# A hybrid decoder step on one core: small transposes and the first tile's router move between and into TensorE's projections

## The chip, the cores and the metric

The kernel runs on one core of one Trainium2 chip. The metric is the device time of one execution in microseconds (us); the kernel before has a median of 1369.7 us over three runs (1369.53 to 1372.69). Timelines count from the start of the profiled span.

## What is computed

One decoder layer for a prompt of 2048 tokens and for 8 sample sequences of 8 tokens, width 1024. Cut to what matters:

```python
u = x * (1.0 + sc1) + sh1
proj = u @ w_in                                   # 1024 x 1536: pool input, recurrent input, gate
y_pool, new_pool = _pool_mixer(p, pool_buf, ...)  # causal window means of 2, 4, 8, 16 rows, then w_pool
xc, new_conv = _causal_conv(xr, conv_buf, ...)    # 4 taps
h_seq, h_last = _rg_lru(xc, h0, ...)              # gated linear recurrence over the tokens
y_lru = h_seq * jax.nn.gelu(gr)
mix = jnp.concatenate([y_pool, y_lru], axis=-1) @ w_out
x = _layer_norm(ALPHA * x + (1.0 + g1) * mix, ln1_g, ln1_b)
u2 = x * (1.0 + sc2) + sh2
y_moe = _hier_moe(u2, ...)                        # top-1 of 4 groups, top-2 of 4 experts in it
x = _layer_norm(ALPHA * x + (1.0 + g2) * y_moe, ln2_g, ln2_b)
```

The layer also returns new states: the last 15 pool rows, the last 3 conv rows and the last recurrent state, for the prompt and for each sample sequence.

## The kernel before, in words

Five engines run programs written out by hand: TensorE (`pe`), VectorE (`dve`), ScalarE (`act`), GpSimd (`pool`) and SyncE (`sp`), which issues nearly all transfers. Each runs its instructions in the order in which they are written; semaphores named in `S[...]` tie them together. So an instruction that waits holds everything behind it on its engine, SP's issues too.

A product in float32 is made of three matmuls of rounded parts (`split_product`, lines 1537 to 1539): high by high, high by low and low by high. The high part is a ScalarE copy, the low part a subtraction on GpSimd or VectorE.

*Chunks.* The prompt goes through the first half in eight chunks of 256 tokens (`NCH`). In each, `mixers` runs 12 projections of 24 matmuls with 256 columns into banks 2 and 3 in turn; ScalarE evacuates each (`proj_evac`), VectorE makes the convolution, the pooling sums and the recurrence, and GpSimd the gate products. Before a chunk, `turn_chunk` turns its input: 16 transposes, recorded at line 1484. Seven chunks run in a loop. Then, before the last one, TensorE turns the sample states in three groups of four transposes into bank 7 (`state_rows` 0 to 2, line 1627), ScalarE copies each group to SBUF (line 822), and each group waits for the copy before it. SP loads one quarter of `w_out` and stores the states after the third copy.

*Between the halves.* While the last chunk runs, `w_out` is split: ScalarE makes its high parts (`out_hi`, line 760), GpSimd four low parts (line 618) and VectorE four. The chunks' results go through `yT_d` in DRAM and come back tile by tile.

*Tiles.* The second half has 17 tiles of 128 tokens. `out_proj(t)` is 2 halves (h) of 8 steps (k) of three matmuls with 512 columns, 48 in all, into two of banks 0 to 3. VectorE's `ln(t)` norms the result and makes `u2`. `turn_u2(t)` turns `u2` in two groups of four transposes into banks 4 and 5 (line 1484), ScalarE copies them (`u2T_evac`, line 833), and `router(t)` makes 20 logits with 8 matmuls into bank 6 (line 1673), which VectorE adds up (line 1211, `router_out`). From tile 3 on, `turn_u2(t - 2)` stands before step (h, k) = (1, 3) of `out_proj(t)` and `router(t - 2)` before (1, 7). Tile 0 has no such place: after `out_proj(2)` come the prompt's states (`state_rows` 3 and 4, and one transpose at line 1701), then `turn_u2(0)`, `router(0)`, and only then `out_proj(3)`. ScalarE makes the square root of each norm (`deviation`, line 838) and the high part of a tile's `yT` (`split_y`, line 767), in one queue with the copies of the states.

Behind the tiles come the choice of experts, the gathers, 48 slots of expert work and the last norm.

Of the kernel before, what the change touches and what calls it, by code (L numbers as in the profile page):

```python
# [5 lines left out]
P = 128  # L6
D = 1024
KD = D // P
# [81 lines left out]
def build(nc, A):  # L90
    with ExitStack() as ctx:
# [604 lines left out]
        def _(act):  # L696
# [20 lines left out]
            def chunk(i, last=False):  # L717

                for m in range(2 * NG):
                    j = m % NG  # L720
                    act.wait_ge(S["proj_ready"], 12 * i + m + 1)

                    if m < NG:
                        act.wait_ge(S["xr_free"], NG * i - NG + j + 1)
                        dst = xr_buf[:, j, CB:CB + C]
                    else:
                        act.wait_ge(S["p_free"], NG * i - NG + j + 1)
                        dst = p_buf[:, j, PB:PB + C]
                    act.activation(dst, bank[2 + m % 2][:, 0:C], ACT.Identity, bias=proj_b[:, m:m + 1]).then_inc(S["proj_evac"], 1)  # L729
                    if last and m >= NG:  # L730
                        out_hi(m - NG, 16 * 4, "w_out_in")
                gates(i, C)
                for j in range(NG):
                    act.wait_ge(S["proj_ready"], 12 * i + 2 * NG + j + 1)
                    act.wait_ge(S["ylru_ready"], NG * i - NG + j + 1)
                    act.activation(gel[:, j, :], bank[2 + j % 2][:, 0:C], ACT.Gelu_apprx_tanh,
                                   bias=proj_b[:, 2 * NG + j:2 * NG + j + 1]).then_inc(S["proj_evac"], 1)
                    if j == 0:
                        act.wait_ge(S["y_stored"], 16 * TPC * i - 16 * TPC + 16)
                    else:  # L740
# [12 lines left out]
                roots(i, C)  # L753
# [66 lines left out]
            def state_rows(n, dst, rows, cols):  # L820
                act.wait_ge(S["out_mm"], n + 1)
                act.activation(dst[0:rows, 0:cols], bank[7][0:rows, 0:cols], ACT.Copy).then_inc(S["out_evac"], 1)


            for n, (dst, rows, cols) in enumerate(((row_a, NS, DH), (row_b, NS, DH), (row_c, DEC_B, DH))):
                state_rows(n, dst, rows, cols)
            chunk(NCH, last=True)


# [10 lines left out]
            split_y(2, 0, 2)  # L840
            deviation(0, 0)
            split_y(3, 1, 2)
            deviation(1, 1)

            for n, (dst, rows, cols) in enumerate(((row_d, PB, DH), (row_e, CB, DH), (hP, NG, P))):
                state_rows(3 + n, dst, rows, cols)
            with act.Fori(1, NT // 2 - 1) as j:
                for b in range(2):
                    u2T_evac(2 * j + b - 2)
                    split_y(2 * j + b + 2, b, j + 2)  # L850
                    deviation(2 * j + b, b)
# [629 lines left out]
        def _(pe):  # L1481
# [86 lines left out]

                return NG + order if order < NG else order - NG if order < 2 * NG else order

            def mixers(i, turn_next):
                for order in range(3 * NG):
                    if order == 2 * NG:
                        gates(i, (0, 1), C)
                    if order == 2 * NG + 1:
                        gates(i, (2, 3), C)
                    pe.wait_ge(S["proj_evac"], 12 * i + order - 1)
                    project(i, column(order), order, C, KD * (i - 1) if order == 0 else None)
                    if order > 2 * NG:
                        pool_group(i, order - 2 * NG - 1, C)  # L1580
                pool_group(i, NG - 1, C)
                if turn_next is not None:
                    turn_next()
# [44 lines left out]
                last.then_inc(S["out_mm"], 1)  # L1628


            pe.wait_ge(S["prj_copied"], 1)
            pe.wait_ge(S["uT_lo_ok"], KD * NCH)
            state_rows(0, lambda g: prj_s[:, g, :], NS)
            state_rows(1, lambda g: prj_s[:, NG + g, :], NS)
            state_rows(2, lambda g: h0_s[:, g, :], DEC_B)
            pe.wait_ge(S["out_evac"], 3)
            mixers(NCH, None)


            def out_proj(t, b, n=P, first=False, turn_before=None, route_before=None, count_before=None):  # L1640
                pe.wait_ge(S["yT_lo_ok"], t + 1)
                if not first:

                    pe.wait_ge(S["mix_used"], t - 1)
                for h in range(2):
                    for k in range(KD):
                        if turn_before is not None and h == 1 and k == 3:

                            turn_before()
                        if count_before is not None and h == 0 and k == 5:  # L1650
                            count_before()
                        if route_before is not None and h == 1 and k == 7:
                            route_before()
                        cols = slice(512 * h, 512 * h + 512)
                        last = split_product(bank[2 * b + h][0:n, :], yT_hi[b][:, k, 0:n], yT_lo[b][:, k, 0:n],
                                             w_out_hi[:, k, cols], w_out_lo[:, k, cols], k == 0, k == KD - 1)
                last.then_inc(S["mix_ready"], 1)
# [34 lines left out]
                                     start=start, stop=not start)  # L1692
                last.then_inc(S["cnt_mm"], 1)

            out_proj(2, 0)
            pe.wait_ge(S["ylru_ready"], NG * NCH + NG)
            pe.wait_ge(S["pool_evac"], NG * NCH + NG)
            state_rows(3, lambda g: p_buf[:, g, 0:PB], PB)
            state_rows(4, lambda g: xr_buf[:, g, 0:CB], CB)
            pe.wait_ge(S["out_evac"], 5)  # L1700
            pe.transpose(bank[7][0:NG, 0:P], h_last[:], ident[:]).then_inc(S["out_mm"], 1)
            pe.wait_ge(S["rt_in"], 64)
            turn_u2(0, 0, first=True)
            router(0, first=True)
            for t in range(3, NT):
                out_proj(t, t % 2, P if t < NT - 1 else NS, turn_before=lambda: turn_u2(t - 2, t % 2),
                         route_before=lambda: router(t - 2),
                         count_before=(lambda: count(COUNT_IN.index(t))) if t in COUNT_IN else None)
            turn_u2(NT - 2, 1)
            router(NT - 2)  # L1710
            turn_u2(NT - 1, 0, NS)
# [136 lines left out]
```

## Time and profile before

| | |
|---|---|
| three runs, median | 1369.7 us |
| the profiled execution | 1373.8 us, span 1372.0 us, mean granted TensorE clock 0.949 |
| PE busy | 1246.8 us (91%) |
| DVE busy | 932.1 us (68%) |
| ACT busy | 503.2 us (37%) |
| POOL busy | 358.5 us (26%) |
| chain that ended last | PE 63%, DVE 22%, issue 5%, ACT 4%, DMA 3% |

PE is TensorE's matmuls, DVE is VectorE, ACT is ScalarE, POOL is GpSimd and SPq is SP's queue of transfers. The chunks take the span from about 160 to 524 us, the tiles from 526 to about 790. The chain of waits is followed back from the last instruction; an engine's idle time counts only where it lies on that chain. An idle time in square brackets stands before the instruction of its row, with what ended it. A matmul's duration overlaps the next one's start, so that matmuls are read by the distance of their starts.

### The profile page before, as it was taken

To read this page: it belongs to the slowest core of one execution; us is meant where nothing else is said; L and a number is where in the kernel's file an instruction comes from. 1 tells how busy PE (TensorE), PEld (TensorE's weight loads), DVE (VectorE), ACT (ScalarE), POOL (GpSimd) and SP (SyncE) were. 2 spreads that over 40 slices of the span, in tenths; PEclk is the share of its full clock that TensorE was granted. 3 is DMA by queue.
4 is the path that set the end of the run, shared out by engine and by line. 5 is a ranking of instruction groups with operands and counts; after the bars stand their busy time and mean duration, and the time that the engine had idled before them with its cause. 6 is when DMAs were issued, how large, how long until landed. Compare 5 with 4: busy or idle time off the path is not lost.

```text
span 1372.0 us, 23166 instructions
## 1 busy us (share of the span) xinstructions
PE 1246.8 (91%) x6695; PEld 979.1 (71%) x6696; DVE 932.1 (68%) x1827; ACT 503.2 (37%) x936; POOL 358.5 (26%) x439
## 2 busy tenths in 40 slices
PE   7796899999999898999999729999999999999596
PEld 1122599999999797788877528888888888888342
DVE  1005559888989898889899986555666556523188
ACT  1010444355344543111111123454555455422175
POOL 0004022122212253121121023443445445532100
PEclk9897899999999999999999859999999999999798
DMA  8992010222202535434334367878998898874673
GB/s 264 388 340 73 1 39 23 69 92 92 81 11 92 187 110 175 153 123 164 143 123 131 114 223 238 226 196 214 275 269 231 243 266 245 243 181 87 186 289 146
DMA packets 119241, 231.36 MB, mean 169 GB/s; under 512 B 11413, under 2 KB 70041, under 8 KB 119157
## 3 DMA queue, kind: packets, MB, share of 16 engines
q1 hardware_dynamic: 105375, 180.50, 38.2%
q0 software_dynamic: 13824, 50.34, 16.0%
q8 instruction: 22, 0.36, 0.1%
q14 instruction: 20, 0.16, 0.0%
HBM read 161.49 MB, written 69.97 MB: 169 GB/s over the span
## 4 chain that ended last, share of the span: by engine, by line
PE 63%; DVE 22%; issue 5%; ACT 4%; DMA 3%; SPq 1%; POOL 1%; DVEq 1%; ACTq 0%; POOLq 0%
PE bank L1537 16%; PE bank L1539 16%; PE bank L1538 16%; PE bank L1484 5%; PE bank L1511 5%; DVE arena L1184 2%; PE bank L1602 2%; DVE arena L1072 2%; DVE ada_arena L1465 1%; DVE arena L1058 1%; DMA arena<-in_w_in 1%; PE bank L1558 1%; PE bank L1673 1%; DVE st L1187 1%; DVE arena L1200 1%
## 5 line engine op out<-in xcount | busy, mean ns | idle before, releaser
L1537 PE MATMUL bank<-parts 128*128 128x256 f32 (+2 forms) x1472 | 512.2, 348 | 19.3 <-DVE parts L1381 10.6
L1539 PE MATMUL bank<-parts 128*128 128x256 f32 (+2 forms) x1472 | 497.2, 338 | 0.0
L1538 PE MATMUL bank<-parts 128*128 128x256 f32 (+2 forms) x1472 | 496.8, 337 | 0.0
L1537 PEld LDWEIGHTS bank<-parts 128*128 128x128 f32 x1472 | 283.1, 192 | 52.4 <-issue 14.9
L1539 PEld LDWEIGHTS bank<-parts 128*128 128x128 f32 x1472 | 282.7, 192 | 28.9
L1538 PEld LDWEIGHTS bank<-parts 128*128 128x128 f32 x1472 | 283.4, 193 | 26.0
L1484 PE MATMUL bank<-ident,arena 128*128 128x128 f32 (+4 forms) x788 | 116.7, 280 | 12.9 <-DMA arena<-u_d,tok_i 6.1
L1484 PEld LDWEIGHTS bank<-ident,arena 128*128 128x128 f32 (+4 forms) x788 | 94.0, 146 | 39.4 <-DVE parts L1049 7.8
L1374 DVE TENSOR_TENSOR parts<-arena,parts x90 | 104.9, 1221 | 15.0 <-ACT parts L886 14.3
L1386 DVE TENSOR_TENSOR arena<-arena,bank 128x256 f32<-128x256 f32 x48 | 20.2, 420 | 133.5 <-ACT arena L896 125.8
L1511 PE MATMUL bank<-ada_arena,cT 128*9 128x512 f32 x192 | 87.0, 616 | 16.4 <-DMA ada_arena<-in_w_ada 16.4
L603 POOL TENSOR_TENSOR arena<-arena 128x256 f32<-128x256 f32 (+1 forms) x36 | 26.1, 728 | 270.0 <-DVE h_last L1118 247.3
L886 ACT ACTIVATE parts<-arena x90 | 88.7, 1057 | 0.2 <-issue 0.2
L662 POOL DMA_INDIRECT y_d<-arena,tok_out x48 | 84.3, 1756 | 16.5 <-issue 16.5
L896 ACT ACTIVATE arena<-bank 128x256 f32<-128x256 f32 x48 | 18.4, 384 | 178.0 <-PE bank L1539 173.4
L729 ACT ACTIVATE arena<-bank,proj_b 128x256 f32<-128x256 f32 x64 | 30.4, 475 | 139.2 <-PE bank L1539 139.2
L1511 PEld LDWEIGHTS bank<-ada_arena,cT 128*9 128x9 f32 x192 | 17.7, 93 | 84.0 <-issue 84.0
L1397 DVE TENSOR_SCALAR arena<-bank,wslot 128x512 f32<-128x512 f32 x48 | 36.0, 749 | 49.1 <-PE bank L1539 46.3
L1381 DVE TENSOR_TENSOR parts<-bank,parts 128x512 fp32r<-128x512 f32 x96 | 61.8, 685 | 9.5 <-ACT parts L891 6.9
L659 POOL COPY tok_out<-tok_i 128x1 int32 (+1 forms) x48 | 15.6, 324 | 194.5 <-DMA y_d<-arena,tok_out 152.5
L906 ACT ACTIVATE arena<-bank,wslot 128x512 f32<-128x512 f32 x48 | 33.0, 689 | 79.7 <-PE bank L1539 75.2
L1537 PE MATMUL bank<-parts,y_arena 128*128 128x512 f32 (+1 forms) x144 | 59.5, 413 | 2.1 <-POOL y_arena L624 2.1
(254 smaller groups left out, 1864.8 us busy)
## 6 DMA issues: line engine op xcount, KB each, us to landing
ada_arena<-in_w_ada SPq DMA_DIRECT2D x12, 2048.0 KB, 11.0
arena<-in_w_gate SPq DMA_DIRECT2D x16, 1024.0 KB
arena<-in_w_up SPq DMA_DIRECT2D x16, 1024.0 KB
arena<-in_w_down SPq DMA_DIRECT2D x16, 1024.0 KB
y_d<-zero SPq DMA_DIRECT2D x17, 512.0 KB, 6.2
arena<-in_x_prompt SPq DMA_DIRECT2D x8, 1024.0 KB, 7.1
yT_d<-arena SPq DMA_DIRECT2D x16, 512.0 KB, 4.6
arena<-yT_d SPq DMA_DIRECT2D x16, 512.0 KB, 5.7
```

What stands on the lines that cost most here:

```text
L662: pool.indirect_dma_start(out=y_d, out_offset=bass.IndirectOffsetOnAxis(ap=tok_out[b][:, 0:1], axis=0), in_=y_sb[b], in_offset=None, compu ...
L729: act.activation(dst, bank[2 + m % 2][:, 0:C], ACT.Identity, bias=proj_b[:, m:m + 1]).then_inc(S["proj_evac"], 1)
L886: act.activation(part(w_hi, e & 1, n), raw_part(e & 1, n), ACT.Copy).then_inc(S["w_hi"], 1)
L906: act.activation(y_sb[b][:, 0:512], bank[5][:, :], ACT.Copy, scale=wslot[:, ds(s, 1)]).then_inc(S["y_act"], 1)
L1374: dve.tensor_tensor(part(w_lo, e & 1, n), raw_part(e & 1, n), part(w_hi, e & 1, n).bitcast(F32), ALU.subtract).then_inc(S["w_lo"], 1)
L1381: dve.tensor_tensor(xT_lo[:, k, :], bank[h][:, :].rearrange("p (k n) -> p k n", n=P), xT_hi[:, k, :].bitcast(F32), ALU.subtract).then_inc( ...
L1397: dve.tensor_scalar(y_sb[b][:, 512:1024], bank[6][:, :], wslot[:, ds(s, 1)], None, ALU.mult).then_inc(S["y_dve"], 1)
L1484: return pe.transpose(out, in_, ident[0:rows, 0:rows])
L1511: last = pe.matmul(bank[n][0:NM, :], cT[:, k, :], w_ada[n][:, k, :], start=k == 0, stop=k == KD - 1)
L1537: pe.matmul(out, x_hi, w_hi, start=start, stop=False)
L1538: pe.matmul(out, x_hi, w_lo, start=False, stop=False)
L1539: return pe.matmul(out, x_lo, w_hi, start=False, stop=stop)
```

## The change

Two things move, on TensorE and in step with it on ScalarE.

In the last chunk, `mixers` calls `sample_states(order)` after each projection: the three groups of sample states now stand behind the projections 0, 1 and 2, and the wait for the third copy before projection 3. On ScalarE the copies stand behind the evacuations of the same projections.

In the tiles, `out_proj` takes a table `between` of steps before which something is done. The prompt's states come at steps (0, 2), (0, 5) and (1, 0) of `out_proj(2)`, `turn_u2(0)` at (1, 6), and `router(0)` at (0, 3) of `out_proj(3)`. On ScalarE `deviation(1, 1)` goes behind the three copies. VectorE, GpSimd and SP keep their programs.

```diff
+                    if last and m < 3:
+                        state_rows(m, *((row_a, NS, DH), (row_b, NS, DH), (row_c, DEC_B, DH))[m])
...
-            for n, (dst, rows, cols) in enumerate(((row_a, NS, DH), (row_b, NS, DH), (row_c, DEC_B, DH))):
-                state_rows(n, dst, rows, cols)
             chunk(NCH, last=True)
...
             split_y(3, 1, 2)
-            deviation(1, 1)
-
             for n, (dst, rows, cols) in enumerate(((row_d, PB, DH), (row_e, CB, DH), (hP, NG, P))):
                 state_rows(3 + n, dst, rows, cols)
+            deviation(1, 1)
...
                     project(i, column(order), order, C, KD * (i - 1) if order == 0 else None)
+                    if states is not None:
+                        states(order)
...
-            pe.wait_ge(S["prj_copied"], 1)
-            pe.wait_ge(S["uT_lo_ok"], KD * NCH)
-            state_rows(0, lambda g: prj_s[:, g, :], NS)
-            state_rows(1, lambda g: prj_s[:, NG + g, :], NS)
-            state_rows(2, lambda g: h0_s[:, g, :], DEC_B)
-            pe.wait_ge(S["out_evac"], 3)
-            mixers(NCH, None)
+            def sample_states(order):
+                if order == 0:
+                    pe.wait_ge(S["prj_copied"], 1)
+                    state_rows(0, lambda g: prj_s[:, g, :], NS)
+                if order == 1:
+                    state_rows(1, lambda g: prj_s[:, NG + g, :], NS)
+                if order == 2:
+                    state_rows(2, lambda g: h0_s[:, g, :], DEC_B)
+                if order == 3:
+                    pe.wait_ge(S["out_evac"], 3)
+
+            mixers(NCH, None, states=sample_states)
...
-                        if turn_before is not None and h == 1 and k == 3:
-
-                            turn_before()
-                        if count_before is not None and h == 0 and k == 5:
-                            count_before()
-                        if route_before is not None and h == 1 and k == 7:
-                            route_before()
+                        if (h, k) in between:
+                            between[h, k]()
...
-            out_proj(2, 0)
-            pe.wait_ge(S["ylru_ready"], NG * NCH + NG)
-            pe.wait_ge(S["pool_evac"], NG * NCH + NG)
-            state_rows(3, lambda g: p_buf[:, g, 0:PB], PB)
-            state_rows(4, lambda g: xr_buf[:, g, 0:CB], CB)
-            pe.wait_ge(S["out_evac"], 5)
-            pe.transpose(bank[7][0:NG, 0:P], h_last[:], ident[:]).then_inc(S["out_mm"], 1)
-            pe.wait_ge(S["rt_in"], 64)
-            turn_u2(0, 0, first=True)
-            router(0, first=True)
+            def last_states(n):
+                if n == 3:
+                    pe.wait_ge(S["ylru_ready"], NG * NCH + NG)
+                    pe.wait_ge(S["pool_evac"], NG * NCH + NG)
+                    state_rows(3, lambda g: p_buf[:, g, 0:PB], PB)
+                if n == 4:
+                    state_rows(4, lambda g: xr_buf[:, g, 0:CB], CB)
+                if n == 5:
+                    pe.wait_ge(S["out_evac"], 5)
+                    pe.transpose(bank[7][0:NG, 0:P], h_last[:], ident[:]).then_inc(S["out_mm"], 1)
+
+            def first_router():
+                pe.wait_ge(S["rt_in"], 64)
+                router(0, first=True)
+
+            out_proj(2, 0, between={(0, 2): lambda: last_states(3), (0, 5): lambda: last_states(4), (1, 0): lambda: last_states(5),
+                                    (1, 6): lambda: turn_u2(0, 0, first=True)})
             for t in range(3, NT):
...
+                between = {(1, 3): lambda: turn_u2(t - 2, t % 2), (1, 7): lambda: router(t - 2)}
+                if t == 3:
+                    between[0, 3] = first_router
+                if t in COUNT_IN:
+                    between[0, 5] = lambda: count(COUNT_IN.index(t))
+                out_proj(t, t % 2, P if t < NT - 1 else NS, between=between)
```

TensorE before, from the last matmul of `out_proj(2)` (line 1539) to the first two of `out_proj(3)`; the rows with `ident` are transposes, the rows with 128x20 the router, and the brackets name the semaphores waited for:

```order
L1539 MATMUL bank<-parts,y_arena 128x512
L1627 MATMUL bank<-ident,arena 15x128 [waits out_evac,pool_evac,ylru_ready]
L1627 MATMUL bank<-ident,arena 15x128 x3
L1627 MATMUL bank<-ident,arena 3x128 [waits out_evac]
L1627 MATMUL bank<-ident,arena 3x128 x3
L1701 MATMUL bank<-ident,h_last 4x128 [waits out_evac]
L1484 MATMUL bank<-ident,arena 128x128 [waits u2_ready,rt_in]
L1484 MATMUL bank<-ident,arena 128x128 x7
L1673 MATMUL bank<-arena 128x20 [waits u2T_ok]
L1673 MATMUL bank<-arena 128x20 x7
L1537 MATMUL bank<-parts 128x512 [waits mix_used,yT_lo_ok]
L1538 MATMUL bank<-parts 128x512
```

TensorE in the changed kernel at the end of the same projection; its line numbers from 1480 on differ a little, 1536 to 1538 being `split_product` and 1483 the turn:

```order
L1536 MATMUL bank<-parts,y_arena 128x512
L1537 MATMUL bank<-parts,y_arena 128x512
L1538 MATMUL bank<-parts,y_arena 128x512
L1483 MATMUL bank<-ident,arena 128x128 [waits u2_ready]
L1483 MATMUL bank<-ident,arena 128x128 x7
L1536 MATMUL bank<-parts,y_arena 128x512
L1537 MATMUL bank<-parts,y_arena 128x512
L1538 MATMUL bank<-parts,y_arena 128x512
L1536 MATMUL bank<-parts,y_arena 128x512
L1537 MATMUL bank<-parts,y_arena 128x512
L1538 MATMUL bank<-parts,y_arena 128x512
L1536 MATMUL bank<-parts 128x512 [waits mix_used,yT_lo_ok]
```

The turn stands two steps, six matmuls, before the end of `out_proj(2)`; the states stand further up in it, and the router nine matmuls into `out_proj(3)`.

ScalarE before, from the high part of tile 2 (`split_y`, line 767, into `y_arena`) to the copies of the prompt's states:

```order
L767 ACTIVATE y_arena<-arena 128x1024 [waits mix_ready,yTt0]
L838 ACTIVATE sd<-mv 128x1 [waits var_ready]
L767 ACTIVATE parts<-arena 128x1024 [waits mix_ready,yTt1]
L838 ACTIVATE sd<-mv 128x1 [waits var_ready]
L822 ACTIVATE arena<-bank 15x512 [waits out_mm]
L822 ACTIVATE arena<-bank 3x512 [waits out_mm]
L822 ACTIVATE hP<-bank 4x128 [waits out_mm]
```

ScalarE in the changed kernel, the same stretch (769 is `split_y`, 824 the copy of the states):

```order
L769 ACTIVATE y_arena<-arena 128x1024 [waits mix_ready,yTt0]
L838 ACTIVATE sd<-mv 128x1 [waits var_ready]
L769 ACTIVATE parts<-arena 128x1024 [waits mix_ready,yTt1]
L824 ACTIVATE arena<-bank 15x512 [waits out_mm]
L824 ACTIVATE arena<-bank 3x512 [waits out_mm]
L824 ACTIVATE hP<-bank 4x128 [waits out_mm]
L838 ACTIVATE sd<-mv 128x1 [waits var_ready]
```

The square root of tile 1, which waits for VectorE's variance, has moved behind the three copies, which wait for TensorE.

## Rows read from the trace of the kernel before

**Rows 1.** Timeline of PE, last chunk (start us, us, engine, line, operation, idle before)

```profile
468.15 1.61 PE L1484 MATMUL bank<-ident,arena 128*128 128x128 f32 x8 [0.43 <-DVE parts L1049]
...
476.23 0.58 PE L1537 MATMUL bank<-parts 128*128 128x256 f32 x1 [0.68 <-ACT arena L822]
...
518.50 0.39 PE L1537 MATMUL bank<-parts 128*128 128x256 f32 x1 [2.79 <-ACT arena L736]
...
526.08 0.62 PE L1537 MATMUL bank<-parts,y_arena 128*128 128x512 f32 x1 [2.08 <-POOL y_arena L624]
```

**Rows 2.** Chain of waits, 455 to 600 us (start us, us, what)

```profile
498.16 9.90 POOL parts L618 x4
...
509.78 6.28 DMA yT_d<-arena
...
527.22 1.24 DVE arena L1071
...
545.08 1.26 DVE arena L1180 x2
...
566.26 2.77 PE bank L1673 x16
...
571.34 0.43 PE bank L1539
...
575.17 0.23 PE bank L1538
...
592.84 0.87 PE bank L1484 x8
```

**Rows 3.** Timeline of PE, first matmuls of tiles 2, 4, 6; state transposes

```profile
549.79 0.40 PE L1537 MATMUL bank<-parts,y_arena 128*128 128x512 f32 x1
...
560.98 0.60 PE L1627 MATMUL bank<-ident,arena 128*15 128x128 f32 x4
...
584.98 0.40 PE L1537 MATMUL bank<-parts,y_arena 128*128 128x512 f32 x1
...
612.45 0.40 PE L1537 MATMUL bank<-parts,y_arena 128*128 128x512 f32 x1
```

**Rows 4.** Timeline of DVE, norms of tiles 0 to 2

```profile
556.87 1.23 DVE L1207 TENSOR_TENSOR arena<-arena 128x1024 f32<-128x1024 f32 x1
...
566.54 1.23 DVE L1207 TENSOR_TENSOR arena<-arena 128x1024 f32<-128x1024 f32 x1
569.13 0.18 DVE L1211 TENSOR_TENSOR logits<-bank,arena 128x20 f32<-128x20 f32 x1 [1.37 <-PE bank L1673]
...
574.35 0.17 DVE L1194 RECIPROCAL rs<-sd 128x1 f32<-128x1 f32 x1 [0.82 <-ACT sd L838]
...
584.40 0.18 DVE L1211 TENSOR_TENSOR logits<-bank,arena 128x20 f32<-128x20 f32 x1 [2.79 <-PE bank L1673]
```

**Rows 5.** Timeline of ACT, one high part, a square root, copies of `u2`

```profile
493.75 1.05 ACT L760 ACTIVATE parts<-arena 128x1024 fp32r<-128x1024 f32 x1
...
562.35 0.20 ACT L838 ACTIVATE sd<-mv 128x1 f32<-128x1 f32 x1 [10.56 <-DVE mv L1192]
...
565.12 1.08 ACT L833 ACTIVATE arena<-bank 128x512 f32<-128x512 f32 x2 [0.19 <-PE bank L1484]
```

**Rows 6.** Timeline of SP's queue, fourth load of `w_out`

```profile
476.25 0.35 SPq L397 DMA_DIRECT2D arena<-in_w_out  x1
```

**Rows 7.** Stretches: us, busy per engine (PE, PEld, DVE, ACT, POOL), PEclk, DMA, GB/s

```profile
476.00:479.00 3.00, 2.77 (x13) 2.77 (x14) 2.86 (x7) 0.17 (x1) 0.73 (x1) 0.50 0.49 168
519.00:522.00 3.00, 3.00 (x18) 3.00 (x17) 3.00 (x4) 3.00 (x5) 0.00 (x0) 0.57 0.21 23
570.00:574.00 4.00, 4.00 (x11) 3.13 (x10) 3.38 (x7) 0.83 (x1) 0.00 (x0) 0.50 0.62 194
590.00:594.00 4.00, 4.00 (x23) 3.34 (x22) 3.62 (x8) 0.89 (x3) 0.00 (x0) 1.00 0.78 232
```

**Rows 8.** Waits from 569 to 800 us (total us, times, longest us)

```profile
DVE logits L1211 <- PE bank L1673: 10.0, 7, 2.8
```

More of the change, by code:

```diff
@@ L1569, in column, with mixers @@
                 return NG + order if order < NG else order - NG if order < 2 * NG else order
-            def mixers(i, turn_next):
+            def mixers(i, turn_next, states=None):
                 for order in range(3 * NG):
@@ L1628, in state_rows, with out_proj @@
                 last.then_inc(S["out_mm"], 1)
-            pe.wait_ge(S["prj_copied"], 1)
-            pe.wait_ge(S["uT_lo_ok"], KD * NCH)
-            state_rows(0, lambda g: prj_s[:, g, :], NS)
-            state_rows(1, lambda g: prj_s[:, NG + g, :], NS)
-            state_rows(2, lambda g: h0_s[:, g, :], DEC_B)
-            pe.wait_ge(S["out_evac"], 3)
-            mixers(NCH, None)
-            def out_proj(t, b, n=P, first=False, turn_before=None, route_before=None, count_before=None):
+            def sample_states(order):
[9 more added lines that the diff above has]
+            mixers(NCH, None, states=sample_states)
+            def out_proj(t, b, n=P, first=False, between={}):
                 pe.wait_ge(S["yT_lo_ok"], t + 1)
@@ L1693, in count @@
                 last.then_inc(S["cnt_mm"], 1)
-            out_proj(2, 0)
-            pe.wait_ge(S["ylru_ready"], NG * NCH + NG)
-            pe.wait_ge(S["pool_evac"], NG * NCH + NG)
-            state_rows(3, lambda g: p_buf[:, g, 0:PB], PB)
-            state_rows(4, lambda g: xr_buf[:, g, 0:CB], CB)
-            pe.wait_ge(S["out_evac"], 5)
-            pe.transpose(bank[7][0:NG, 0:P], h_last[:], ident[:]).then_inc(S["out_mm"], 1)
-            pe.wait_ge(S["rt_in"], 64)
-            turn_u2(0, 0, first=True)
-            router(0, first=True)
-            for t in range(3, NT):
-                out_proj(t, t % 2, P if t < NT - 1 else NS, turn_before=lambda: turn_u2(t - 2, t % 2),
-                         route_before=lambda: router(t - 2),
-                         count_before=(lambda: count(COUNT_IN.index(t))) if t in COUNT_IN else None)
+            def last_states(n):
[13 more added lines that the diff above has]
+                                    (1, 6): lambda: turn_u2(0, 0, first=True)})
+            for t in range(3, NT):
+                between = {(1, 3): lambda: turn_u2(t - 2, t % 2), (1, 7): lambda: router(t - 2)}
[4 more added lines that the diff above has]
+                out_proj(t, t % 2, P if t < NT - 1 else NS, between=between)
             turn_u2(NT - 2, 1)
```

## The prediction

> **What bounds the kernel now.** I read the chain of waits first, then the timelines of TensorE, VectorE and ScalarE around the two places that the diff touches, then the waits from 569 us on, and the granted clock at the few stretches that need it. The reader is to see that the two places differ.
>
> The first place is the step from the seventh to the eighth (last) chunk. TensorE ends the transposes of the chunk's input at 468.15 + 1.61 = 469.76, turns the three sample states with waits between, and starts the first projection at 476.23: 6.5 us [rows 1]. This gap isn't on the chain. There the chain runs through VectorE's recurrence of the chunk before to GpSimd's low parts of w_out (498.16 to 508.06), the store of yT_d that SP queues behind them (6.28 us), ScalarE, the last projection on TensorE, ScalarE again, and VectorE's recurrence of the last chunk (527.22), which runs into the first norm at 545.08 [rows 2]. TensorE waits for ScalarE 2.79 us before that last projection and 2.08 us for GpSimd before the first output projection [rows 1].
>
> The second place is the end of the output projection of tile 2. Its 48 matmuls run from 549.79 to 560.98; tile 3's begin only after the states' transposes, the first tile's turn and its router, which runs until 566.26 + 2.77 = 569.03 [rows 2, 3]. Here TensorE is on the chain without a break: for 8 us it does little, and the first matmuls of tile 3 then come 0.43 us apart instead of 0.23 [rows 2], the granted clock being 0.50 in 570 to 574, its lower level of 1.2 GHz, against 1.00 in 590 to 594 [rows 7]. VectorE waits for TensorE meanwhile: 1.37 us before the logits of tile 0 and 2.79 us before those of tile 1 [rows 4], and from 569 to 800 it waits 10.0 us in seven such waits [rows 8].
>
> **The change, part by part.** *Second place, the part that should pay.* From the start of tile 2's projection to the start of tile 4's are 584.98 - 549.79 = 35.19 us [rows 3]. The changed order has in that stretch 96 matmuls, two turns of eight transposes, two routers and nine state transposes. Tiles 4 and 5, which have no such gap, take 612.45 - 584.98 = 27.47 us with 96 matmuls, two turns and two routers [rows 3]. The nine transposes come on top. Inside a projection eight transposes take 0.87 us [rows 2], so nine take 0.98; by the row of four outside one (0.60 [rows 3]) they take 1.35. They can't be a gain, since they stand in a queue that is full otherwise; I take 1.0, by the row in the like place. Sum: 35.19 - 27.47 - 1.0 = 6.7 us earlier at the start of tile 4.
>
> It holds only if the moved steps don't wait where they now stand, because everything behind them in TensorE's queue would wait too. One by one:
> - States 3 to 5 need the last outputs of GpSimd and ScalarE's copies. The pooled and recurrent outputs are complete before the first norm begins (545.08 [rows 2]), TensorE asks after 551. ScalarE has the copies now ahead of the second square root, which otherwise holds it until 562.35 [rows 5], so it can serve them at once.
> - The turn of tile 0 comes after 42 of 48 matmuls, at 549.79 + 42 x 0.233 + 1.0 = 560.6 (0.233 is 11.19 / 48). u2 is complete at 556.87 + 1.23 = 558.1 [rows 4]: 2.5 us to spare.
> - The router of tile 0 comes 9 matmuls into tile 3: tile 2 ends at 549.79 + 11.19 + 1.0 + 0.87 = 562.85, so at 564.95. ScalarE does the square root of tile 1 first (562.35 + 0.20 [rows 5]), then the two copies (1.08 [rows 5]): 563.63. Spare 1.3 us. Its result is there at about 566.8; VectorE asks at 566.54 + 1.23 = 567.77 [rows 4].
> - SP waits in order for ScalarE's last state copy before it goes on to the next loads, so it is free earlier. The reload of yT for tile 4 made ScalarE late for a square root, 0.82 instead of 0.27 us of wait on VectorE [rows 4]; that 0.55 goes too.
>
> What is late next is VectorE. Tile 2's norm begins at 567.77 instead of 569.13. From logits to logits it took 584.40 - 569.13 = 15.27, without the waits of 2.79 and 0.55 that is 11.93 [rows 4]. Two such tiles end at 567.77 + 23.86 = 591.6, and TensorE delivers tile 4 at 549.79 + 28.47 + 13.74 = 592.0 (half of 27.47 for one tile). So VectorE keeps up by 0.4 us, TensorE stays the bound there, and as VectorE needs 11.9 us a tile against 13.7, the reserve grows until the first choice of experts. The 10.0 us of VectorE's waits later on [rows 8] show that it can follow. I find nothing behind it that runs by its own time; the expert part begins when the last logits are there.
>
> *First place.* Removed is the gap of 6.5 us, and the first projection loses its low clock (0.50 in 476 to 479 [rows 7]). Added are twelve transposes between projections, 1.3 to 1.8 us by the rows above. TensorE is some 5 to 8 us ahead for the rest of the chunk. I value this at nothing: the GpSimd pass at 498.16 starts behind GpSimd's own earlier work, the store and ScalarE follow from it, and TensorE meets the same end of its wait at 518.50 [rows 1, 2], which grows from 2.79 to about 9 us. SP's fourth load of w_out waits for the third state's copy. It left at 476.25 [rows 6]; now three projections (24 matmuls at half of 0.233, 2.8 us each) and their transposes with their waits come first, about 481.5. The first high part that uses it was made at 493.75 [rows 5] and has until 497.1 (498.16 less 1.05 for its own copy), so the load may take 15 us; hidden. The cover fails only past that, and each us then is one on the chain.
> The longer wait can cost a little: the last projection, 24 matmuls, ran mostly at the low clock already (0.57 in 519 to 522 [rows 7]). Half a 512-column price, (0.43 - 0.23) / 2 = 0.1 us, for the eight or so that didn't, is 0.8 us at most; were it all at full clock it would gain 1.6. Both fall on VectorE's recurrence and then on the norms, where 0.4 us is spare and more is made up a tile later. So -0 to +0.3 at the end.
>
> The sum is made against the profiled execution: 1373.8 us, span 1372.0, so 1.8 around it. It would become 1367.1. The median of the three runs is 1369.7, 4.1 below; the stretch of the sum is bound by the same work in each, so the 6.7 is taken from it: 1363.0 us.
>
> **A rule against it.** In the steady tiles a turn of eight transposes inside a projection takes 0.87 us and the clock stays 1.00 [rows 2, 7]. The Trainium skill, "TensorE: Matmul & The Clock Gate", Part 4 on PE-mode transpose, holds that transposes don't count as busy for the clock in the way matmuls do, so that the full clock isn't granted for them. By that rule the new groups of four and eight would bring low clock; by the rows they don't.
>
> **Rivals.**
> 1. *VectorE becomes the bound at once.* For it: it has only 0.4 us of reserve at tile 4, and the low parts of yT on GpSimd will meet other VectorE operations than before. Against: it needs 11.9 us a tile against TensorE's 13.7. Then only its own lost waits come back, 1.37 + 0.55 + 2.79 = 4.7 us: 1365.0; with the 0.8 of the last projection 1365.8.
> 2. *The clock falls behind the inserted transposes.* Twelve matmuls at 0.43 instead of 0.23 are 2.4 us; once gives 1365.4, in both tiles 1367.8, no change that can be told. The rule above is the reason for it, the full clock around the existing turns the reason against.
> 3. *Slower: the last chunk runs at the low clock*, because between its projections there are now transposes that wait for ScalarE's copies. A projection of 24 matmuls then costs 24 x 0.1 = 2.4 us more. TensorE has 2.79 + 6.5 - 1.3 = 8.0 us until it delays the last projection; all eleven before that at the low clock are 26.4, so 18.4 late, less 6.7: 1381. It makes the kernel slower from (8.0 + 6.7) / 2.4, seven such projections, on. For it: after the state block the clock was 0.50. Against: that block was nearly empty, while now each group of four stands between 24 matmuls.
>
> **How the numbers follow.** The forecast gets 0.74, rivals 1, 2 and 3 get 0.12, 0.09 and 0.05. The forecast's own range is 1361 to 1365.5: 0.4 for the state transposes, about 1 for small waits, and 1.5 for the spread of runs. Rivals 1 and 2 carry it up to 1367.5; downward a lucky last projection and the spread give 1360. A measurement of this kernel tells a difference of about 0.3%, 4.1 us, from none: faster means under 1365.6. The forecast gives 0.71 of that, rival 1 0.05 and rival 2 0.02, together 0.78; slower is rival 3, 0.05; the rest is 0.17.
>
> **What would show it.** On TensorE, tile 3's first matmul follows tile 2's last without a gap, at about 562.9 when the clocks of both traces agree before 549, matmuls 0.23 apart, and tile 4 starts about 28.5 us after tile 2. VectorE's waits for the logits of tiles 0 and 1 are gone. In the last chunk the first projection follows the input's transposes at once and the wait before the last one is about 9 us. It is wrong if TensorE waits inside tile 2's or tile 3's projection, if the clock there is under 1.00, or if tile 2 starts later than 549.8.

## The result, and the profile after

| | before | after |
|---|---|---|
| median of five runs | 1370.4 us (1369.5 to 1372.7) | 1363.8 us (1363.0 to 1365.3) |
| ratio | | 0.995, interval 0.9935 to 0.9965 |
| span of the profiled execution | 1372.0 us | 1361.2 us |
| mean granted TensorE clock | 0.949 | 0.951 |
| PE busy | 1246.8 us | 1240.9 us |
| DVE busy | 932.1 us | 928.6 us |

The kernel is 6.6 us faster by the medians; the forecast was 1363.0 us. The two profiled spans differ by 10.8 us, which is more: about 4 us of that lies in no stretch that the change touches (1.4 us ahead of the last chunk, 1.1 us in the later tiles, 1.5 us in the expert part), and single runs of either kernel lie 2 to 3 us apart. So what follows is read from stretches between two marks of one trace, and the end time from the medians.

*Second place.* TensorE's timeline after, from the start of tile 2's projection to the start of tile 4's (columns as in [rows 1]; 1628 and 1705 are the states' transposes, 1483 the turn, 1674 the router, 1536 to 1538 the projection):

```profile
548.33 0.40 PE L1536 MATMUL bank<-parts,y_arena 128*128 128x512 f32 x1
...
549.73 0.60 PE L1628 MATMUL bank<-ident,arena 128*15 128x128 f32 x4
...
554.80 0.27 PE L1705 MATMUL bank<-ident,h_last 128*4 128x128 f32 x1
...
559.12 1.04 PE L1483 MATMUL bank<-ident,arena 128*128 128x128 f32 x8
...
561.16 0.40 PE L1538 MATMUL bank<-parts,y_arena 128*128 128x512 f32 x1
561.40 0.40 PE L1536 MATMUL bank<-parts 128*128 128x512 f32 x1
...
563.47 1.86 PE L1674 MATMUL bank<-arena 128*128 128x20 f32 x16
...
576.82 0.40 PE L1536 MATMUL bank<-parts,y_arena 128*128 128x512 f32 x1
```

No row carries an idle time in brackets: states, turn and router run without a wait, and tile 3 starts 0.24 us behind tile 2's last matmul. From 548.33 to 576.82 are 28.49 us; before it was 35.19 [rows 3]. The chain of waits gives what the inserted steps take there:

```profile
549.89 0.44 PE bank L1628 x4
...
559.28 0.87 PE bank L1483 x8
...
563.63 1.69 PE bank L1674 x16
```

Two groups of 0.44 and 0.12 for the single transpose (from its start, 554.80, to that of the second matmul behind it, 555.15, are 0.35 us, less 0.23 for the matmul between) make 1.00 us for the nine.

The granted clock of the stretches after (columns as in [rows 7]):

```profile
470.00:476.00 6.00, 6.00 (x54) 6.00 (x53) 5.19 (x9) 3.42 (x9) 0.74 (x1) 1.00 0.24 85
517.00:520.00 3.00, 3.00 (x16) 3.00 (x16) 3.00 (x7) 2.81 (x5) 0.05 (x1) 0.50 0.14 10
549.00:562.00 13.00, 13.00 (x66) 10.39 (x65) 12.21 (x16) 3.74 (x8) 2.63 (x1) 1.00 0.24 86
571.00:575.00 4.00, 4.00 (x26) 3.49 (x24) 3.90 (x5) 1.09 (x2) 0.20 (x1) 1.00 0.99 383
```

In the tiles, where the clock was at its lower level of 1.2 GHz behind the gap [rows 7], it is now at the upper one, 2.4 GHz. VectorE, which waited three times there [rows 4], after:

```profile
566.19 0.17 DVE L1210 TENSOR_TENSOR logits<-bank,arena 128x20 f32<-128x20 f32 x1
...
570.85 0.16 DVE L1193 RECIPROCAL rs<-sd 128x1 f32<-128x1 f32 x1 [0.27 <-ACT sd L838]
570.93 1.36 DVE L1198 SCALAR_TENSOR_TENSOR arena<-arena,mv,ada_arena 128x1024 f32<-128x1024 f32 x1
...
576.24 0.18 DVE L1210 TENSOR_TENSOR logits<-bank,arena 128x20 f32<-128x20 f32 x1
...
590.09 0.18 DVE L1210 TENSOR_TENSOR logits<-bank,arena 128x20 f32<-128x20 f32 x1 [1.22 <-PE bank L1674]
```

The waits before the logits of tiles 0 and 1 are gone, that for the square root is the usual 0.27, and at tile 2 VectorE waits for TensorE again: TensorE stayed the bound.

*First place.* TensorE's timeline after, last chunk, for [rows 1]:

```profile
466.72 1.61 PE L1483 MATMUL bank<-ident,arena 128*128 128x128 f32 x8 [0.43 <-DVE parts L1048]
468.23 0.36 PE L1536 MATMUL bank<-parts 128*128 128x256 f32 x1
...
504.28 1.22 PE L1564 MATMUL bank<-arena 128*128 128x256 f32 x2 [2.32 <-DVE arena L1100]
...
510.23 0.70 PE L1564 MATMUL bank<-arena 128*128 128x256 f32 x2 [0.83 <-DVE arena L1100]
...
515.93 0.58 PE L1536 MATMUL bank<-parts 128*128 128x256 f32 x1 [5.00 <-ACT arena L738]
...
524.60 0.62 PE L1536 MATMUL bank<-parts,y_arena 128*128 128x512 f32 x1 [2.28 <-POOL y_arena L624]
```

The gap of 6.5 us before the first projection is gone, and 8.15 us of waits stand further down, where there were 2.79: twice for VectorE's pooling (L1100, feeding the pooling product on line 1564) and once for ScalarE. The chain of waits after takes the same road as in [rows 2] as far as the store. Before, it went on through ScalarE, the last projection and VectorE's recurrence (527.22) to the first norm; after, it goes through GpSimd's low part of yT (line 624) to the first output projection, and on along TensorE:

```profile
496.72 9.84 POOL parts L618 x4
...
507.65 5.84 DMA yT_d<-arena
...
519.95 4.51 POOL y_arena L624
524.60 0.62 PE bank L1536
```

From the start of line 618 to the first matmul of the tiles are 524.60 - 496.72 = 27.88 us, before 526.08 - 498.16 = 27.92 [rows 1, 2]: nothing gained there. To the start of tile 2 it is 51.61 us after and 51.63 before [rows 3].

### The profile page after: what moved, and what is told of

It reads as the page before. It is cut to its first block, busy times and chain, and to the rows that moved or that the text cites. A ratio compares the mean times of both kernels' runs of the same rounds, so it can differ in the third digit from the quotient of the medians.

```text
span 1361.2 us, 23166 instructions
## 1 busy us (share of the span) xinstructions
PE 1240.9 (91%) x6695; PEld 977.1 (72%) x6696; DVE 928.6 (68%) x1827; ACT 503.2 (37%) x936; POOL 355.0 (26%) x439
## 4 chain that ended last, share of the span: by engine, by line
PE 66%; DVE 19%; issue 5%; ACT 4%; DMA 3%; SPq 1%; POOL 1%; DVEq 0%; ACTq 0%; POOLq 0%
PE bank L1536 17%; PE bank L1538 17%; PE bank L1537 17%; PE bank L1483 5%; PE bank L1510 5%; PE bank L1603 2%; DVE ada_arena L1464 1%; DVE arena L1183 1%; DMA arena<-in_w_in 1%; DVE arena L1057 1%; PE bank L1557 1%; DVE arena L1071 1%; PE bank L1674 1%; DVE ada_arena L1450 1%; DMA ada_arena<-in_w_ada 1%
## 5 line engine op out<-in xcount | busy, mean ns | idle before, releaser
L659 POOL COPY tok_out<-tok_i 128x1 int32 (+1 forms) x48 | 12.4, 257 | 190.3 <-DMA y_d<-arena,tok_out 145.5
```

## The experiments

All times are medians beside runs of the kernel before on the same chip. "Tile 2 to tile 4" is the stretch of 35.19 and 28.49 us above, with the two starts in brackets; diffs are against the changed kernel unless it says otherwise.

**The second place alone.** The sample states are turned in one block before the last chunk again, on TensorE and on ScalarE:

```diff
-                    if last and m < 3:
-                        state_rows(m, *((row_a, NS, DH), (row_b, NS, DH), (row_c, DEC_B, DH))[m])
...
-            mixers(NCH, None, states=sample_states)
...
+            state_rows(0, lambda g: prj_s[:, g, :], NS)
+            state_rows(1, lambda g: prj_s[:, NG + g, :], NS)
+            state_rows(2, lambda g: h0_s[:, g, :], DEC_B)
...
+            mixers(NCH, None)
```

> Only the second part is done: the prompt's states, the first tile's turn and its router stand inside the projections of tiles 2 and 3; the sample states stand before the last chunk as in the kernel before. My theory (all of the gain is in the gap between tiles 2 and 3): 6.7 us faster than before, and from the start of tile 2's projection to that of tile 4's 28.5 us. Rival (the head start of the last chunk pays too): 3 to 5 us faster, the rest missing.

Measured: 1364.3 us, ratio 0.995 (0.9936 to 0.9965), tile 2 to tile 4 28.49 us (549.23 to 577.72). The gap was back in its trace (clock 0.86 in 470 to 476, 0.50 in 476 to 479), and line 618 to tile 0 took 27.93 us. The whole gain is there without the first place.

**The first place alone.** The states, the turn and the router go behind tile 2's projection again, and ScalarE's second square root before the copies:

```diff
+            deviation(1, 1)
             for n, (dst, rows, cols) in enumerate(((row_d, PB, DH), (row_e, CB, DH), (hP, NG, P))):
                 state_rows(3 + n, dst, rows, cols)
-            deviation(1, 1)
...
+            out_proj(2, 0)
+            for n in (3, 4, 5):
+                last_states(n)
+            turn_u2(0, 0, first=True)
+            first_router()
...
```

> Only the first part is done: the sample states stand between the projections of the last chunk; the prompt's states, the first tile's turn and router stand between tiles 2 and 3 as before. My theory: no difference to before (within 1 us), TensorE's wait before the last projection of the chunk grows from 2.8 to some 5 to 9 us, and tile 2 starts no earlier against GpSimd's low parts of w_out. Rival (the head start pays): 2 to 4 us faster. Rival (the longer wait lowers the clock of the last projection and this reaches the norms): up to 1 us slower.

Measured: 1370.4 us, ratio 0.9996 (0.9985 to 1.0008), 12 runs. Tile 2 to tile 4 took 35.20 us (549.05 to 584.25). TensorE's timeline of this kernel behind tile 2's projection:

```profile
562.31 0.60 PE L1628 MATMUL bank<-ident,arena 128*3 128x128 f32 x4 [1.47 <-ACT arena L824]
563.59 0.27 PE L1705 MATMUL bank<-ident,h_last 128*4 128x128 f32 x1 [0.68 <-ACT arena L824]
...
565.56 2.77 PE L1674 MATMUL bank<-arena 128*128 128x20 f32 x16 [0.83 <-ACT arena L833]
```

and the clock behind it:

```profile
568.00:573.00 5.00, 5.00 (x13) 3.94 (x13) 4.25 (x9) 0.61 (x1) 0.00 (x0) 0.50 0.70 212
```

This also says what the 6.70 us were made of. In before the block ran from 560.98 to 569.03 [rows 2, 3], 8.05 us; inserted, the same instructions take 1.00 + 0.87 + 1.69 = 3.56. That is 4.5 us: waits for ScalarE (here 1.47, 0.68 and 0.83), the router partly at the low clock (2.77 us instead of 1.86), and starts that overlapped nothing. The remaining 2.2 us are some eleven matmuls of tile 3 at 0.43 instead of 0.23 us.

**The square root first.** The changed kernel, with nothing but ScalarE's order put back:

```diff
+            deviation(1, 1)
             for n, (dst, rows, cols) in enumerate(((row_d, PB, DH), (row_e, CB, DH), (hP, NG, P))):
                 state_rows(3 + n, dst, rows, cols)
-            deviation(1, 1)
```

> The changed kernel, with ScalarE's square root of tile 1 left where it was, ahead of the three copies of the prompt's states. The root waits for VectorE's variance of tile 1, 562.4 on the clock of the kernel before; the second group of states, which TensorE now meets at 553.9 inside tile 2's projection, waits for the first copy behind it. My theory (everything behind a moved step waits with it): TensorE stands about 9 us inside tile 2's projection and runs some ten matmuls at the low clock after it, from the start of tile 2 to that of tile 4 39 to 40 us instead of 28.5; 11 us slower than the changed kernel, 3 to 6 us slower than before. Rival (VectorE's reserve takes it up): at most 3 us slower than the changed kernel.

Measured: 1375.0 us, ratio 1.0029 (1.0018 to 1.004): slower than before. ScalarE's timeline and TensorE's of this kernel:

```profile
561.41 0.20 ACT L838 ACTIVATE sd<-mv 128x1 f32<-128x1 f32 x1 [10.56 <-DVE mv L1191]
561.52 0.57 ACT L824 ACTIVATE arena<-bank 15x512 f32<-15x512 f32 x1
```

```profile
562.14 1.01 PE L1628 MATMUL bank<-ident,arena 128*3 128x128 f32 x4 [9.21 <-ACT arena L824]
```

ScalarE stands before the square root until VectorE has the variance of tile 1. The first copy waits behind it, the second group of transposes waits for that copy, and all of tile 2's projection stands behind the group. Tile 2 to tile 4 becomes 39.61 us (548.83 to 588.44), 11.12 more than in the changed kernel: 9.21 of wait, the rest mostly matmuls at the low clock behind it (0.78 on average in 562 to 571). Against before it is 4.42 us at tile 4 and 4.0 us in the medians. One line on ScalarE, 0.2 us of work, so decides the sign of the change.

**States inside, turn and router behind.** Two tests split the second place. In the first, only the states stand in tile 2's projection:

```diff
-            out_proj(2, 0, between={(0, 2): lambda: last_states(3), (0, 5): lambda: last_states(4), (1, 0): lambda: last_states(5),
-                                    (1, 6): lambda: turn_u2(0, 0, first=True)})
+            out_proj(2, 0, between={(0, 2): lambda: last_states(3), (0, 5): lambda: last_states(4), (1, 0): lambda: last_states(5)})
+            turn_u2(0, 0, first=True)
+            first_router()
```

> The changed kernel, with the first tile's turn and router behind tile 2's projection, as before the change; only the states (and the square root behind their copies) stay moved. My theory: TensorE waits about 1 us for ScalarE's copies of u2, then tile 3 starts; from tile 2's start to tile 4's about 30 us if the clock stays at its higher level, 1.5 us slower than the changed kernel; 32 us if this wait lowers the clock, 3.5 us slower. Rival (turn and router are what paid): 5 us or more slower than the changed kernel.

Measured: 1364.2 us, ratio 0.995 (0.9937 to 0.9964); tile 2 to tile 4 29.54 us (550.30 to 579.84).

**Router between the projections.** In the second, the turn stands inside too, and only the router stands between tiles 2 and 3:

```diff
+            first_router()
             for t in range(3, NT):
                 between = {(1, 3): lambda: turn_u2(t - 2, t % 2), (1, 7): lambda: router(t - 2)}
-                if t == 3:
-                    between[0, 3] = first_router
```

> The changed kernel, with the first tile's router between the projections of tiles 2 and 3 and not nine matmuls into the latter; the turn stays inside tile 2's. My theory: TensorE waits 0.8 to 1 us for ScalarE's second copy, from tile 2's start to tile 4's 29.3 to 29.5 us, about 1 us slower than the changed kernel. Rival (the clock falls at the wait): 31 us and 3 us slower. Rival (the copies are there in time): no difference.

Measured: 1363.8 us, ratio 0.9947 (0.9934 to 0.9959); tile 2 to tile 4 29.48 us (550.05 to 579.53). TensorE's timelines of the two kernels have the same one wait, for the copies of the turned `u2`. States inside:

```profile
564.35 1.93 PE L1674 MATMUL bank<-arena 128*128 128x20 f32 x16 [0.83 <-ACT arena L833]
```

Router between:

```profile
564.05 1.93 PE L1674 MATMUL bank<-arena 128*128 128x20 f32 x16 [0.76 <-ACT arena L833]
```

So the router's place inside tile 3 saves 1.0 us and the turn's place nothing more; the other 5.7 of 6.7 us come from taking the states' transposes out of the gap, with ScalarE's new order for their copies. The two medians don't resolve that 1.0 us (both lie within 0.5 us of the changed kernel's). Where it goes by the end I can't say from one profile of each: from the start of tile 4 to the choice of experts the ten traces take 214.9 to 217.5 us, which is more than the 1.0 us at issue.

**Earlier store.** The road from line 618 to the first tile was not shortened by the change. Its longest transfer is the store of yT, which SP queues behind the low parts of `w_out`. Test: issue it before them.

```diff
+            store_y(NCH - 1)
             for b in range(2):
...
-            store_y(NCH - 1)
```

> The changed kernel, and SP issues the store of the seventh chunk's results before it waits for GpSimd's low parts of w_out, not behind them. In the traces of both kernels that store is what ScalarE waits for when TensorE stands idle before the last projection. My theory: this wait goes (from 5.0 us to under 1), the last projection ends about 8 us earlier, but VectorE's recurrence starts less than 1 us earlier, since ScalarE's square roots stand behind the high part of tile 1, whose load waits for VectorE's first low part; TensorE's first output projection starts up to 2.3 us earlier, as soon as VectorE's four low parts are there. At the end 0.5 to 1.5 us faster than the changed kernel, 7 to 8 us faster than before. Rival (the store was the bound): 3 us or more faster than the changed kernel. Rival (the store was covered): no difference to the changed kernel.

Measured: 1365.1 us, ratio 0.9953 (0.9938 to 0.9967); line 618 to tile 0 27.85 us. No gain, and the rows say why. GpSimd's timeline of this kernel, then VectorE's, then TensorE's:

```profile
515.91 2.38 POOL L624 TENSOR_TENSOR y_arena<-arena,y_arena 128x1024 fp32r<-128x1024 f32 x1
```

```profile
516.02 2.31 DVE L1099 TENSOR_TENSOR fix<-arena,inv_cnt 128x15 f32<-128x15 f32 x1
...
522.15 4.62 DVE L1111 TENSOR_TENSOR parts<-arena,parts 128x1024 fp32r<-128x1024 f32 x4
```

```profile
527.03 0.77 PE L1536 MATMUL bank<-parts,y_arena 128*128 128x512 f32 x1 [4.54 <-DVE parts L1111]
```

VectorE's low parts in the changed kernel:

```profile
517.62 4.63 DVE L1111 TENSOR_TENSOR parts<-arena,parts 128x1024 fp32r<-128x1024 f32 x4
```

The store came earlier, and GpSimd's low part of yT with it. But TensorE now waits for VectorE's low parts of `w_out`, and these come later than in the changed kernel: line 618 begins at 499.18 here, so they begin 22.97 us behind it, against 517.62 - 496.72 = 20.90 in the changed kernel. The early GpSimd pass met VectorE's pooling, where an operation on 15 columns that takes 0.16 to 0.17 us with GpSimd idle took 2.31 us. In the changed kernel the same pass came later, met the low parts, and was itself stretched (4.51 us instead of 2.38). So what the store gained on GpSimd was lost on VectorE.

**Earlier store and earlier roots.** The same, with ScalarE's roots of the last chunk before its first high part of yT:

```diff
+                    roots(i, C)
                     act.wait_ge(S["proj_ready"], 12 * NCH + 12)
                     split_y(1, 1, 1, first=True)
-                roots(i, C)
+                if not last:
+                    roots(i, C)
```

> As the one before, and ScalarE makes the square roots of the last chunk before the high part of tile 1, not behind it. My theory: VectorE's recurrence follows its four low parts of w_out at once, about 3.5 us earlier, tile 2's projection starts about 2.3 us earlier, and the kernel is 2 to 3 us faster than the changed kernel, 8.5 to 9.5 us faster than before. Rival (the first output projection doesn't start earlier): no faster than the one before.

Measured: 1364.5 us, ratio 0.9952 (0.9937 to 0.9967); line 618 to tile 0 27.85 us, TensorE's wait there 4.53 us for VectorE. Nothing again, but the same collision is in it: 2.31 us for the operation on 15 columns, the low parts 22.97 us behind line 618. So these two runs show that the earlier store doesn't pay as it stands; what it would give without the collision they leave open. What was left to test was GpSimd's passes holding up VectorE, the four of line 618 above all.

**All low parts on VectorE.** To test that, GpSimd's four passes of line 618 go to VectorE, where they stand behind the pooling (with the earlier store and roots kept):

```diff
-            for n, k in enumerate(OUT_ORDER[0:4]):
-                pool.wait_ge(S["wout_hi"], n + 1)
-                pool.tensor_tensor(w_out_lo[:, k, :], w_out[k], w_out_hi[:, k, :].bitcast(F32),
-                                   ALU.subtract).then_inc(S["wout_lo_pool"], 1)
...
-                    for n, k in enumerate(OUT_ORDER[4:KD]):
-                        dve.wait_ge(S["wout_hi"], 4 + n + 1)
+                    for n, k in enumerate(OUT_ORDER):
+                        dve.wait_ge(S["wout_hi"], n + 1)
...
```

> The changed kernel with the early store and the early square roots, and VectorE makes all eight low parts of w_out behind its pooling, GpSimd none. My theory, formed from the run with the early store alone (the low parts on VectorE ended at the same time after GpSimd's pass, 27.9 us behind its start, whatever the store did): the last chunk is bound by GpSimd's passes holding up VectorE's pooling. Without GpSimd's pass of 9.9 us the pooling takes some 11 us instead of 21, the eight low parts 9.3, so VectorE is through about 4 us earlier, the first output projection starts 3 to 5 us earlier, and the kernel is 3 to 4 us faster than the changed kernel. Rival (the load of tile 0 behind the low parts, or its low part on GpSimd, ends last): less than 1.5 us faster than the changed kernel.

Measured: 1361.5 us (1360.5 to 1362.8), ratio 0.993 (0.9917 to 0.9943). It is the best version here, 2.4 us under the changed kernel by the medians where 3 to 4 had been expected; its slowest run is under the changed kernel's fastest, 1363.0, though the two ratios' intervals still touch. The two kernels were not run side by side; against the runs of before beside each, the gains are 9.5 and 6.6 us.

The low parts did not end at the same time whatever the store did, as was thought there: they end 25.5 us behind the start of line 618 in the changed kernel (522.25) and 27.6 with the earlier store (526.77). Tile 0 starts equally late in both because another engine ends last, GpSimd in the one and VectorE in the other.

Four of VectorE's first pooling operations, in the changed kernel beside line 618:

```profile
497.08 2.48 DVE L1097 SCALAR_TENSOR_TENSOR arena<-arena 128x241 f32<-128x241 f32 x1
499.49 2.40 DVE L1099 TENSOR_TENSOR fix<-arena,inv_cnt 128x15 f32<-128x15 f32 x1
501.92 2.31 DVE L1100 TENSOR_TENSOR arena<-fix,arena 128x15 f32<-128x15 f32 x1
504.28 2.99 DVE L1103 COPY arena<-arena 128x15 f32<-128x15 f32 x1
```

and in this kernel:

```profile
499.86 0.82 DVE L1095 SCALAR_TENSOR_TENSOR arena<-arena 128x241 f32<-128x241 f32 x1
500.60 0.69 DVE L1097 TENSOR_TENSOR fix<-arena,inv_cnt 128x15 f32<-128x15 f32 x1
501.33 0.18 DVE L1098 TENSOR_TENSOR arena<-fix,arena 128x15 f32<-128x15 f32 x1
501.56 0.57 DVE L1101 COPY arena<-arena 128x15 f32<-128x15 f32 x1
```

10.2 us have become 2.3. From GpSimd's last operation for the chunk before (line 603, at 496.02 in the changed kernel, 498.80 here) to tile 0 it is 25.87 us instead of 28.58 (28.55 with the earlier store and roots and GpSimd's passes kept): 2.7 us, not the 7.9 that VectorE saved. ScalarE's timeline of this kernel shows what is late next, and a window what is lost again in tiles 0 and 1:

```profile
518.37 2.00 ACT L760 ACTIVATE parts<-arena 128x1024 fp32r<-128x1024 f32 x2 [9.37 <-DMA arena<-in_w_out]
```

```profile
529.00:534.00 5.00, 5.00 (x19) 3.95 (x18) 4.79 (x10) 0.00 (x0) 0.95 (x2) 0.83 1.00 346
```

SP's last two loads of `w_out` wait for the low parts, which now come later, so ScalarE waits 9.37 us for them, and behind ScalarE GpSimd's low part of tile 0 ends last, as the rival had it. In 529 to 534 TensorE starts 19 matmuls; the changed kernel has 23 in the same window, at a clock of 1.00. So 1.2 of the 2.7 us are gone at the start of tile 2 (549.59), and the 1.5 that remain, with 0.6 us that the rest of the tiles took less, come near the 2.4 us of the medians.

## Why the prediction was right

It gave 1363.0 us in 1360.0 to 1367.5; 1363.8 came. Most of the 0.8 us between lies in the base: 6.7 was taken from 1369.7, the median of three runs, and five runs gave 1370.4. By its steps:

*The second place's sum.* 28.47 us was forecast for tile 2 to tile 4, 28.49 measured, so 6.70 us saved, against 6.6 us in the medians. That these agree within 0.1 us is partly luck, as the later tiles differ by up to 2.6 us from trace to trace. The steady pair of tiles as the measure was right, since the inserted steps then run as they do there: the nine transposes took 1.00 us (forecast 1.0), the turn 0.87 [rows 2]. A group of four took 0.44 us inside, so the bound by the row outside, 0.60 [rows 3], was rightly left.

*Nothing waits where it now stands.* Right for each: the turn at 559.12 and the router at 563.47 have no idle time before them. Counted from the start of tile 2 they come after 10.79 and 15.14 us, forecast 10.8 and 15.2. The step that looked smallest, ScalarE's copies ahead of the square root, carries it: without it the kernel is slower than before.

*VectorE keeps up.* Right, and the reserve was larger than thought: VectorE waited 1.22 us before tile 2's logits and 0.61 us more for tile 4's first half (590.88), 1.8 us where 0.4 had been forecast. A tile's norm was put at 11.9 us from one tile. In that tile, in before, GpSimd's pass had met line 1199, which took 3.34 us in it; the same operation took 1.36 us after. GpSimd's timeline after, then VectorE's:

```profile
568.81 2.40 POOL L624 TENSOR_TENSOR y_arena<-arena,y_arena 128x1024 fp32r<-128x1024 f32 x1 [15.80 <-ACT y_arena L769]
578.16 2.42 POOL L624 TENSOR_TENSOR parts<-arena,parts 128x1024 fp32r<-128x1024 f32 x1 [6.95 <-ACT parts L769]
```

```profile
568.85 1.29 DVE L1186 BATCH_NORM_STATS2 st<-arena 128x6 f32<-128x512 f32 x2
...
578.35 3.31 DVE L1183 SCALAR_TENSOR_TENSOR arena<-arena 128x1024 f32<-128x1024 f32 x1
```

Tiles 2 and 3 both have a pass. The first fell on the statistics, which took 1.29 us as in tile 1 without a pass (559.10), and that tile needed 10.05 us (576.24 - 566.19). The second fell on line 1183, 3.31 us instead of 1.23, and that tile needed 12.0 (590.09 - 576.24 = 13.85, less waits of 1.22 and 0.60). So the larger reserve is luck: it hung on the operation that the pass met, which the forecast didn't follow. At 12.0 us in both tiles VectorE would still have kept up with TensorE's 13.74. VectorE's waits for logits behind 569 us fell from 10.0 us [rows 8] to 6.6:

```profile
DVE logits L1210 <- PE bank L1674: 6.6, 5, 3.5
```

*The first place is worth nothing.* Right: alone 0.9996. Three details were off without cost. The wait before the last projection was put at about 9 us; 5.00 came, because TensorE, being ahead, met VectorE's pooling first (2.32 and 0.83). With these the waits are 8.15 us. Two of them the forecast had not seen, as in before TensorE came too late to meet them. The last projection ran at the low clock throughout (0.50 in 517 to 520), the dearer of the cases weighed, yet line 618 to tile 0 did not change. SP's fourth load of `w_out` left at 479.09, 480.5 on the clock of before, instead of the 481.5 forecast; the cover held, as line 618 began at 496.72, right behind the operation before it.

*The rule weighed.* The rows decided against it for this case. With groups of four and eight transposes among the projections' matmuls, the clock was 1.00 in 470 to 476, 549 to 562 and 571 to 575. The Trainium skill, "TensorE: Matmul & The Clock Gate", Part 4 on PE-mode transpose, says that a transpose isn't counted as busy in the way a matmul is; no run here was made to test transposes alone, so that may hold, but it cost nothing beside matmuls. What did lower the clock was waiting: behind the gap in before [rows 7] and in the first-place kernel (0.50 in 568 to 573), and behind the 9.21 us of the square-root test. The single waits of 0.83 and 0.76 us in the two tests that split the second place left it at 1.00 (566 to 570).

*The rivals.* VectorE was not the bound, the clock did not fall, and the last chunk did not run at the low clock, but for its last projection: none of the three showed.

## What to carry to other kernels

Price a gap against a stretch of the same kernel that has no gap: the difference holds the waits, the late starts and the low clock behind them, and needs no model. When work moves into a queue that is always full, list for every waiting instruction what its partner engine has in front of the answer; one 0.2 us operation out of order there turned 6.6 us of gain into 4.0 us of loss. And a wait that is taken away far ahead of a join comes back at the join: here a gap of 6.5 us became 8.15 us of waits where there had been 2.79, and the 1.0 to 1.3 us of the inserted transposes.

## What the runs showed of the hardware that I had not expected

A long GpSimd pass and many of VectorE's operations ran by turns. The four passes of line 618 took 9.84 us in the changed kernel's chain above, 2.46 us each, and in that time VectorE finished one operation each, whether it had 241 columns or 15 (2.48, 2.40, 2.31, 2.99 us above). In the last run, beside GpSimd's gate products of 0.8 to 0.9 us, the four took 0.82, 0.69, 0.18 and 0.57; in the changed kernel's last round of pooling (515.99 to 516.90), with GpSimd idle, 0.41, 0.17, 0.17 and 0.15. So an operation of 0.2 us costs as much as a large one beside a long pass, and many small operations are the worst company. GpSimd is held too: its pass at 519.95, beside VectorE's low parts, took 4.51 us instead of 2.38. But the statistics (1.29 us) weren't held by the pass at 568.81. What a pass costs is read from the operations that it meets, and a transfer that starts it earlier can make it meet dearer ones.

The Trainium skill, "SBUF — State Buffer", section "Who interferes with whom", describes an exclusive lock on a port pair that VectorE and GpSimd share, for operations with two inputs in SBUF among others. The turn-taking agrees with it; the rows are of whole instructions and don't show the port itself.
